# Decay of the scan's state and the inputs scaled for it, moved from VectorE to GpSimd, in a hybrid decoder step

## What was changed

Both multiplications of the list's steps leave VectorE's program and enter GpSimd's, in the order of the steps. The addition to the state stays on VectorE. The decay gets two waits: for ScalarE's copy of the slice in the chunk before (`s_Sb`), and for the addition of the unit before (`s_S`). TensorE gets one wait for `dxe` in the sample tile.

```diff
--- before.py
+++ after.py
@@ -805,6 +805,7 @@
                     bk, b, u = bank(('cdall', t, 0))
                     open_bank(u, b)
                     pe.wait_ge(s_cd, 2)
+                    pe.wait_ge(s_dx, 4 * SMP + 2)
                     for ci in range(16):
                         i = T.matmul(bk[:, ci * 16:(ci + 1) * 16], lhsT=H8[:, ci % 4 * 128:(ci % 4 + 1) * 128], rhs=RM[:, ci // 4 * 16:(ci // 4 + 1) * 16], start=True, stop=True)
                     i.then_inc(full[b], 1)
@@ -1262,19 +1263,6 @@
                         dve.wait_ge(full[sb_], su_)
                     V.tensor_tensor(out=R[c % 2][:], in0=rows[:, tcol(t, c), 0:128].unsqueeze(1).to_broadcast([128, 8, 128]),
                                     in1=cb[:, C_M8:C_M8 + 8].unsqueeze(2).to_broadcast([128, 8, 128]), op=ALU.mult).then_inc(s_R, 1)
-                elif k == 'dxe':
-                    _, _, c, h = s
-                    _, b, u = bank(('xt',) + s[1:])
-                    x = t * 2 + c
-                    hs = h * 16
-                    dve.wait_ge(free[b], fcount[b, u])
-                    if x:
-                        px, pc = divmod(x - 1, 2)
-                        _, sb_, su_ = bank(('st', px, pc, 2 * h + 1))
-                        dve.wait_ge(full[sb_], su_)
-                    dve.wait_ge(s_dte, x + 1)
-                    V.tensor_tensor(out=dxe[:, h * 1024:(h + 1) * 1024].rearrange("p (h d) -> p h d", h=16), in0=xtok[:, h * 1024:(h + 1) * 1024].rearrange("p (h d) -> p h d", h=16),
-                                    in1=dte3[:, tcol(t, c), hs:hs + 16].unsqueeze(2).to_broadcast([128, 16, 64]), op=ALU.mult).then_inc(s_dx, 1)
                 elif k == 'ebc':
                     _, _, c, g = s
                     for h in range(2):
@@ -1322,11 +1310,6 @@
                     x = n_st(t, c, g)
                     bk, b, u = bank(s)
                     Sg = S[:, g * 512:(g + 1) * 512]
-                    if t == 8:
-                        dve.wait_ge(s_Sz, 1)
-                    dve.wait_ge(s_prep, 3 * (t * 2 + c) + 3)
-                    V.tensor_tensor(out=Sg.rearrange("p (h d) -> p h d", h=8), in0=Sg.rearrange("p (h d) -> p h d", h=8),
-                                    in1=cdb3[:, tcol(t, c), g * 8:g * 8 + 8].unsqueeze(2).to_broadcast([128, 8, 64]), op=ALU.mult).then_inc(s_S, 1)
                     dve.wait_ge(full[b], u)
                     dve.wait_ge(s_S, 2 * x - 1)
                     V.tensor_tensor(out=Sg, in0=Sg, in1=bk[:, 0:512], op=ALU.add).then_inc(s_S, 1)
@@ -1458,7 +1441,33 @@
                     if j >= 1:
                         load_weights(j + NW - 1)
                     keep_weights(j)
-                if k == 'sout':
+                if k == 'dxe':
+                    _, _, c, h = s
+                    _, b, u = bank(('xt',) + s[1:])
+                    x = t * 2 + c
+                    hs = h * 16
+                    pool.wait_ge(free[b], fcount[b, u])
+                    if x:
+                        px, pc = divmod(x - 1, 2)
+                        _, sb_, su_ = bank(('st', px, pc, 2 * h + 1))
+                        pool.wait_ge(full[sb_], su_)
+                    pool.wait_ge(s_dte, x + 1)
+                    G.tensor_tensor(out=dxe[:, h * 1024:(h + 1) * 1024].rearrange("p (h d) -> p h d", h=16), in0=xtok[:, h * 1024:(h + 1) * 1024].rearrange("p (h d) -> p h d", h=16),
+                                    in1=dte3[:, tcol(t, c), hs:hs + 16].unsqueeze(2).to_broadcast([128, 16, 64]), op=ALU.mult).then_inc(s_dx, 1)
+                elif k == 'st':
+                    _, _, c, g = s
+                    x = n_st(t, c, g)
+                    Sg = S[:, g * 512:(g + 1) * 512]
+                    if t == 8:
+                        pool.wait_ge(s_Sz, 1)
+                    if x > 4:
+                        pool.wait_ge(s_Sb, x - 4)
+                    if x > 1:
+                        pool.wait_ge(s_S, 2 * x - 2)
+                    pool.wait_ge(s_prep, 3 * (t * 2 + c) + 3)
+                    G.tensor_tensor(out=Sg.rearrange("p (h d) -> p h d", h=8), in0=Sg.rearrange("p (h d) -> p h d", h=8),
+                                    in1=cdb3[:, tcol(t, c), g * 8:g * 8 + 8].unsqueeze(2).to_broadcast([128, 8, 64]), op=ALU.mult).then_inc(s_S, 1)
+                elif k == 'sout':
                     _, b, u = bank(('sout', t, 15))
                     pool.wait_ge(full[b], u)
                     pool.wait_ge(s_Sb, n_st(t, 1, 3))
```

## The computation

```python
dx = dts[..., None] * xs
decay_to_end = jnp.exp(a_cs[:, :, -1:] - a_cs)
states = jnp.einsum('bclgn,bclgh,bclghp->bcghpn', Bs, decay_to_end * dts, xs)
chunk_decay = jnp.exp(a_cs[:, :, -1])

def step(h, inp):
    st, dec = inp
    return h * dec[..., None, None] + st, h
```

## Baseline

| | |
|---|---|
| median of 3 runs | 4122.69 us (4115.38 to 4135.67) |
| the profiled execution's own time | 4110.03 us |
| its span, slowest core (all cores) | 4109.0 us (4082.8 to 4109.0) |
| TensorE matmul busy | 2770.4 us, 67% |
| VectorE busy | 2311.3 us, 56% |
| ScalarE busy | 1744.3 us, 42% |
| GpSimd busy | 364.9 us, 9% |
| chain that ended last | PE 32%, DMA 24%, issue 17%, DVE 16%, ACT 9% |

### One profiled run, no edit

One profiled execution on the slowest core, in us unless ns is written; L12 is line 12 of the kernel. 1 busy time (PEld: TensorE's weight loads), 2 busy tenths in 40 slices (PEclk: granted clock), 3 DMA queues, 4 the chain that ended last, 5 costly groups with the idle time before them and its releaser, 6 DMA issues.

```text
span 4109.0 us, 76702 instructions; the slowest of 8 cores (4082.8 to 4109.0 us)
## 1 busy us (share of the span) xinstructions
PE 2770.4 (67%) x23288; PEld 2004.5 (49%) x23516; DVE 2311.3 (56%) x5530; ACT 1744.3 (42%) x4559; POOL 364.9 (9%) x641
## 2 busy tenths in 40 slices
PE   4565676777777777868686868686767677645313
PEld 2353464546464546545464545555555464522313
DVE  5263565657575757464757575666666565511344
ACT  3351545454544545453545354535454545411200
POOL 1000000000000000001010101010000000015200
PEclk8787899999899989989898999898999999875556
DMA  8767344444435352516262626253534344389556
GB/s 171 165 177 205 116 165 146 157 149 152 160 129 182 128 178 94 196 64 249 75 235 66 227 76 226 84 203 108 183 126 163 130 160 147 118 230 116 78 174 205
DMA packets 217829, 628.13 MB, mean 153 GB/s; under 512 B 58340, under 2 KB 137188, under 8 KB 155144
## 3 DMA queue, kind: packets, MB, share of 16 engines
q0 software_dynamic: 117376, 523.56, 40.5%
q1 hardware_dynamic: 100056, 99.64, 8.0%
HBM read 598.44 MB, written 71.44 MB: 163 GB/s over the span
## 4 chain that ended last, share of the span: by engine, by line
PE 32%; DMA 24%; issue 17%; DVE 16%; ACT 9%; POOL 1%; DVEq 1%; ACTq 0%; SPq 0%; POOLq 0%
PE bank L547 14%; DMA wbuf<-wbf 11%; DMA wbf<-wbuf 4%; PE bank L755 4%; PE bank L765 3%; DMA sss<-gT 3%; PE bank L594 2%; DVE acc L1198 2%; ACT Eb L1002 2%; DVE yt L1311 2%; DVE yt L1306 2%; ACT Pt L961 1%; DVE ogf L1252 1%; DMA wbuf<-wall 1%; DMA sss<-qT 1%
## 5 line engine op out<-in xcount | busy, mean ns | idle before, releaser
L547 PE MATMUL bank<-hT,wbuf 128*128 128x256 bf16 (+2 forms) x8160 | 1099.4, 287 | 184.6 <-DVE ogf L1252 69.9
L547 PEld LDWEIGHTS bank<-hT,wbuf 128*128 128x128 bf16 x8160 | 809.0, 104 | 363.5 <-issue 209.2
L1198 DVE SCALAR_TENSOR_TENSOR acc<-bank,prm_sb,acc 128x256 f32<-128x256 f32 x1152 | 548.9, 482 | 219.8 <-ACT acc L886 132.5
L1442 POOL DMA_DIRECT2D wbuf<-wbf x432 | 228.4, 529 | 3386.4 <-PE bank L547 2745.0
L886 ACT ACTIVATE acc<-bank,prm_sb 128x256 f32<-128x256 f32 x384 | 175.7, 466 | 483.2 <-PE bank L547 483.2
L594 PE MATMUL bank<-wbuf,hT 128*128 128x512 bf16 x1036 | 266.4, 410 | 105.5 <-DMA wbuf<-wbf 77.2
L755 PE MATMUL bank<-ynT,wbuf 128*128 128x256 bf16 (+1 forms) x2176 | 272.3, 282 | 78.1 <-DMA wbuf<-wbf 64.3
L1208 DVE SCALAR_TENSOR_TENSOR t<-bank,prm_sb,rope_sb 128x256 f32<-128x256 f32 x192 | 89.7, 480 | 392.4 <-ACT qsq L919 391.8
L902 ACT ACTIVATE xbcT<-acc,prm_sb 128x256 bf16<-128x256 f32 (+1 forms) x408 | 201.2, 497 | 186.6 <-DVE acc L1198 185.9
L755 PEld LDWEIGHTS bank<-ynT,wbuf 128*128 128x128 bf16 x2176 | 214.4, 102 | 120.3 <-issue 86.3
L1033 ACT ACTIVATE gT<-bank 128x256 bf16<-128x256 f32 (+1 forms) x272 | 100.3, 375 | 365.5 <-DMA sss<-gT 189.8
(11 more groups left out here) (236 smaller groups left out, 5484.5 us busy)
## 6 DMA issues: line engine op xcount, KB each, us to landing
wbuf<-wbf POOLq DMA_DIRECT2D x432, 1024.0 KB, 7.0
xin<-xp SPq DMA_DIRECT2D x64, 512.0 KB, 11.4
wbuf<-wall POOLq DMA_DIRECT2D x27, 1024.0 KB, 9.9
wbf<-wbuf POOLq DMA_DIRECT2D x27, 1024.0 KB, 11.9
yp<-sttr SPq DMA_DIRECT2D x64, 256.0 KB
gT<-sssm SPq DMA_DIRECT2D x22, 512.0 KB, 4.7
sss<-gT SPq DMA_DIRECT2D x22, 512.0 KB, 5.5
qT<-sssm SPq DMA_DIRECT2D x10, 512.0 KB, 4.7
```

Of the source, the lines that this page charges most:

```text
L547: i = T.matmul(bk[:, 0:n], lhsT=wbuf[ws][:, kc, cj * 128:(cj + 1) * 128], rhs=src[:, kc, 0:n], start=(kc == 0), stop=(kc == 7))
L1198: V.scalar_tensor_tensor(out=a, in0=src, scalar=w, in1=a, op0=ALU.mult, op1=ALU.add).then_inc(s_taps, 1)
L1442: G.dma_start(out=wbuf[w][:], in_=wbf[g] if t else wall[g]).then_inc(ld_w[w], 16)
```

## Expected

The prediction took the scan stretch as bound by a chain between TensorE, VectorE and ScalarE, with no engine full. It summed 4122 - 55 (VectorE relieved) + 48 (shared memory path) = 4115 us, between 4060 and 4175 us.

## Timing with the edit

New time over old: 1.0128, so slower.

The changed kernel is slower. It takes 4182.07 us (median of 4 runs, 4164.24 to 4233.7) against 4120.85 us before (4 runs), and the ratio is 1.0128 with a 95% interval of 1.0081 to 1.0176, so 33 to 73 us more. The ratio goes by fast runs alone: the 4233.7 us were measured at a lower granted clock on all cores (0.76 to 0.78) and are left out, and the mean of the other three is 4176 us.

What follows compares the result with a forecast made beforehand.

Steps and rivals of the forecast that it cites:

- relieving VectorE gives 55 us: Scan stretch of 16 prompt tiles: VectorE loses 7.9 us per tile, of which 3 to 4 us is gained, some 55 us.
- GpSimd needs 1.2 us for a decay and 2.4 us for a scaling: GpSimd, scan stretch: two inputs take two to three times a write's 0.9 ns an element; about 14 us per tile.
- the shared memory path takes about 48 us back: VectorE's operations with two SBUF inputs wait 0.3 us for each of ten GpSimd operations, 3 us per tile, 48 us.
- GpSimd has room: GpSimd's queue: it can take about 14 us more per tile; waits for matmuls make up most of 3386 us idle.
- each decay can run long before its addition: Scan stretch: a decay on GpSimd can be done well ahead of the addition to the state; no delay was counted.
- loads behind a decay start only slightly later: GpSimd's queue: weight loads queued behind a decay should start only slightly later; no time was counted for it.
- the time would stay level: Whole kernel: 4115 us against 4122 us, almost no change; chance of staying within 0.5% 0.31.
- The slower case: Each of ten GpSimd operations per tile holds VectorE 0.7 us, 112 us in all, giving 4180 us; slower by over 0.5%: 0.32.

## Looking back

### Why the time rose instead of staying level

The main cause is the order of GpSimd's queue in the first tile. There each load of weights waits, about 12 us long, for a store of the previous group, and the moved operations stand behind these waits. The first decay began at 209.55 us, where VectorE had begun it at 183.3 us, 22 us later counted from the start of the tile; the addition waited 18.64 us for it, and TensorE stood 17.1 us. With the move in the first tile alone the kernel took 23 us more (14 to 31) of the changed kernel's 53 us (33 to 73), and with the stores taken out the move added nothing to that tile (235.7 against 236.4 us). The second part is that in the other tiles the gain was paid back, and a little more: with the move in tiles 1 to 15 alone the kernel took 11 us more (2 to 19). TensorE did wait less for VectorE there, but its matmuls were in progress for 38 us more at a lower granted clock; the reason for that is not shown.

**That relieving VectorE gives 55 us: nearly right.** With the decays and scalings of 15 tiles left out altogether, the kernel was 43 us faster (30 to 56). It was right not to count the whole of VectorE's removed time. But that time was counted too low: the prediction took two scalings a tile from a stretch that holds only two of them, and a tile has four. Removed were 168 us in the whole kernel, not 126 us, and GpSimd got twelve operations a tile, not ten.

**That GpSimd needs 1.2 us for a decay and 2.4 us for a scaling: the first was close, the second too long.** They took 1083 and 1913 ns. The Trainium skill, "GPSIMD Engine Reference", section Performance versus the Vector engine, gives about 2.6 cycles an element for two inputs; by its 1.2 GHz that is, as an estimate, 1.1 us for 512 elements and 2.2 us for 1024. The trace agrees for the decay and is 0.3 us shorter for the scaling in bfloat16.

**That the shared memory path takes about 48 us back: the holds are real, but the time went another way.** In the changed kernel VectorE's groups with two SBUF inputs grew together by about 78 us: the masks of attention by 19.2, its smaller masks by 5.5, the product with the gate of attention by 17.7, the sum of the rotary terms by 11.7, the products for the queries by 12.3, those for the keys by 4.0, the product with the gate z by 5.3 and the rows by 1.9 us. Over 194 GpSimd operations that is 0.40 us each, where the prediction had 0.3 us. In time, leaving the work out of tiles 1 to 15 and moving it there lie 54 us apart, close to the 48 us. That the number came out is in good part luck: the prediction's path was VectorE held up and the chain longer by that, but TensorE's waits for VectorE in 14 of these tiles are 494 us with the move, 489 us with the work left out and 529 us before. What differs is the time of the matmuls, 2278 us with the move and 2240 us in the other two, and the waits for ScalarE, 56 against 44 and 42 us. In a kernel that kept all work on VectorE and had GpSimd do products of the same shapes that nobody waits for, the matmuls had the same 2276 us, so it goes with GpSimd's work and not with the handshakes. One hold, from the changed kernel's timeline of core 7, first GpSimd's scaling and then VectorE's mask:

```profile
1583.71 1.90 POOL L1455 TENSOR_TENSOR dxe<-xtok,dte 128x1024 bf16<-128x1024 bf16 x1 [11.65 <-PE bank L732]
```

```profile
1584.09 1.79 DVE L1245 TENSOR_TENSOR Pt<-Pt,cb_sb 128x512 bf16<-128x512 bf16 x1 [1.29 <-ACT Pt L962]
```

The mask needs 420 ns. It started 0.38 us into the scaling and ended 0.27 us after it. Most masks are untouched, and a few carry the whole growth, as the views of this one line before and after show (minimum, median and maximum in ns):

```profile
L1244 DVE TENSOR_TENSOR Pt<-Pt,cb_sb x240: 414/420/427, 214.3 to 3514.0; 128x512 bf16<-128x512 bf16 x120
```

```profile
L1245 DVE TENSOR_TENSOR Pt<-Pt,cb_sb x240: 407/419/1795, 241.7 to 3585.9; 128x512 bf16<-128x512 bf16 x120
```

**That GpSimd has room, each decay can run long before its addition, and loads behind a decay start only slightly later: this step failed.** It took GpSimd's idle time as room and looked at one direction only, loads behind arithmetic, and so it put the delay of the arithmetic at nothing. The other direction costs the time: arithmetic behind loads. Most of GpSimd's idle time is no room, since it is spent at the head of a queue in order, waiting for something else. In tiles 1 to 15 these waits are for TensorE's own progress, and the operations come in time: with the move there alone VectorE never waits for a decay. In the first tile they are for stores, and with the move there the tile grew by 24.5 us, of which TensorE's single stop is 17.1 us on core 2. The row that told it was in the trace before, among GpSimd's groups:

```profile
L1442 POOL DMA_DIRECT2D wbuf<-wall x27 | 14.7, 547 | 242.7 <-DMA wbf<-wbuf 237.3 <-PE bank L547 5.3
```

The loads of the first tile waited 237.3 us for stores. The prediction read the scan stretch of one middle tile and multiplied by 16, and the first tile isn't like the others.

**That the time would stay level, 4115 us in 4060 to 4175 us: too low.** The measured 4182 us lies just above the range. The slower case that the prediction named, 4180 us, has the number but not the reason: it asked for holds of 0.7 us, 112 us in all, and they were 0.40 us, 78 us in all.

The two partial moves add up to 23 + 11 = 34 us, at the lower end of the 33 to 73 us of the whole change. The sample tile's scalings moved only in the whole change. There two of them take 4.04 us in a row on GpSimd and took 2.35 us on VectorE, and the stretch from the start of that tile's scan to the end grew by 4.8 us (246.4 against 241.6 us); it wasn't moved alone. The clock is in it too: in the profiled execution cores 4 to 7 had a mean granted clock of 0.81, and in the execution in which every core had 0.843 to 0.851 the changed kernel took 4164 us, 43 us more than before. What else lies between 34 and 53 us stays open; the interval doesn't demand more.

### What to carry to other kernels

An engine that is idle most of the time is a free place for work only if its queue isn't standing at a wait when the work gets ready: read what ended its idle time, and in every stage, the first and the last too. Before moving work to GpSimd, count VectorE's operations with two SBUF inputs near it: here each moved operation added 0.4 us to VectorE's busy time, and each added one without a move 0.65 us. Look at the busy time of the engine that sets the pace as well, and not only at its waits: here TensorE's waits for VectorE shrank as hoped, and its matmuls took the gain. A gain that was real on its own (43 us) can be gone by that before the first new wait is counted.

### What the runs showed of the hardware

- A VectorE operation with two SBUF inputs is held until a GpSimd operation that reads two SBUF tensors is done: a mask of 420 ns took up to 1795 ns. On core 7 of the changed kernel all 30 products with the gate of attention that began during a GpSimd product ended 145 to 149 ns after it. VectorE's operations with an input in PSUM were not held: of the rotary products with a factor in SBUF and an input in PSUM 38 overlapped a GpSimd product on that core, and their minimum, median and maximum stayed as they were, as the views before and after show. The Trainium skill, "SBUF — State Buffer", section Terms, says that the pair of ports shared by the two engines is locked for a full instruction and that the loser waits; the timelines here agree.

```profile
L1214 DVE TENSOR_TENSOR t<-bank,rope_sb x192: 413/416/425, 173.0 to 3464.3; 128x256 f32<-128x256 f32 x192
```

```profile
L1215 DVE TENSOR_TENSOR t<-bank,rope_sb x192: 407/415/427, 176.0 to 3533.4; 128x256 f32<-128x256 f32 x192
```

- Held time can be dearer than removed time is worth. With GpSimd's operations doubled on scratch data VectorE's busy time grew by 126 us and the kernel by 130 us (118 to 143), while leaving 133 us of VectorE's busy time out (2311.3 to 2178.1 us) gave back 43 us. The holds fell on the query and key products (419 to 698 ns, 412 to 782 ns). These sit close to the path: on core 5 TensorE's waits for the rotary step beside them grew at two matmul lines from 33.6 to 81.5 us and from 25.7 to 76.8 us.
- Where GpSimd did these products in tiles 1 to 15, moved or doubled, TensorE's mean granted clock was lower (0.844 to 0.854 by core, against 0.857 to 0.867 before and with the work left out), and its matmuls were in progress for 36 to 38 us more in 14 tiles. Which leads to which is not shown.
